# Forget term of the keys as three bf16 rows, forget logits in four column groups, and another order of the first routing steps in a decoder block with experts

## What was changed

Three places. The query's forget term is left out (it is constant along a row of the softmax), and the key's term is written as three bf16 rows for each head, in partitions 0, 32 and 64 onwards; their product has one column of zeros and ones, broadcast, as the stationary side. The eight matmuls of the forget logits go to four groups of 32 columns of the PE array and VectorE adds the four sums. In the routing, tile 0's logits are issued ahead of the last part of the output product, VectorE chooses tile 0's experts ahead of tile 1's residual sum and makes tile 1's second and third bf16 parts itself, and the steps of `ple_project` are spread otherwise.

```diff
-        cum_base = reg_f[:, 0:256]
-        cum_key = reg_f[:, 256:512]
-        cum_q = view(reg_f, 512, 1536, "p (b h t) -> p b h t", b=2, h=2)
+        ones_h = reg_f[0:H, 0:256]
+        cum_key = reg_f[:, 256:384].bitcast(BF16)
...
-            places_free = {E - 2: [("bias_ready", 1), ("scores_done", 8), ("wo_done", NT)],
+            places_free = {E - 2: [("bias_ready", 1), ("cum_parts", 3), ("wo_done", NT)],
...
(GpSimd)
-            pool.wait_ge(s["part_a"], 2 * NT - 1)
-            nc.gpsimd.tensor_tensor(rows_ffn[1], rows_ffn[1], x_parts[:, 1, 0, :],
-                                    ALU.subtract).then_inc(s["part_step"], 1)
-            third_half(pool, nc.gpsimd, 0)
...
(TensorE)
             for k in range(KD):
-                last = nc.tensor.matmul(bank[2][0:H, 0:T], w_f[:, k, :], hnT[:, k, :], start=k == 0, stop=k == KD - 1)
+                g = k % 4
+                last = nc.tensor.matmul(bank[2][32 * g:32 * g + H, 0:T], w_f[:, k, :], hnT[:, k, :], start=k < 4,
+                                        stop=k >= 4, tile_position=(0, 32 * g))
...
-                    pe.wait_ge(s["cum_q_ready"], hp + 1)
                     if u == 0:
+                        pe.wait_ge(s["cum_parts"], 3)
...
-                nc.tensor.matmul(o, cum_q[:, hp % 2, hh, qb * P:(qb + 1) * P], cum_key[:, 0:nk],
+                nc.tensor.matmul(o, head_hot[:, 2 * hp + hh:2 * hp + hh + 1].broadcast_to([P, P]), cum_key[:, 0:nk],
                                  start=False, stop=False)
...
             project_out(1, (2,)).then_inc(s["wo_tiles"], 1)
-            project_out(1, (3,)).then_inc(s["wo_done"], 1)
             pe.wait_ge(router_dma, 32)
             route_logits(0, 0)
+            route_logits(0, 1)
+            project_out(1, (3,)).then_inc(s["wo_done"], 1)
             turn_rows(1, 0, "h_mid", 3)
             turn_rows(1, 1, "h_mid", 4)
-            route_logits(0, 1)
             route_logits(1, 0)
             route_logits(1, 1)
...
-            ple_project(0, ple_steps).then_inc(s["proj_done"], 1)
+            ple_project(0, ple_steps[:2])
...
             last.then_inc(s["rank_done"], 1)
-            ple_project(1, ple_steps[:2])
+            ple_project(0, ple_steps[2:]).then_inc(s["proj_done"], 1)
...
             def first_pass():
-                pe.wait_ge(s["parts_ready"], 3)
+                pe.wait_ge(s["parts_ready"], 2)
                 pe_gather(pe, 0, 0).then_inc(s["first_rows"], 1)
-                ple_project(1, ple_steps[2:3])
+                ple_project(1, ple_steps[:1])
...
-                ple_project(1, ple_steps[3:]).then_inc(s["proj_done"], 1)
+                ple_project(1, ple_steps[1:]).then_inc(s["proj_done"], 1)
...
(ScalarE)
             bf16_part(0, 1, "part_step", 1)
+            route_exp(0)
             act.wait_ge(s["h_mid"], 4)
             square(1, rows_ffn[1])
             bf16_part(1, 0, "normed", NT + 2)
-            route_exp(0)
             bf16_part(1, 1, "part_step", 2)
...
(VectorE)
             nc.vector.tensor_scalar(f_tmp[:, 0, :], bank[2][0:H, 0:T], b_f[:, 0:1], None,
+                                    ALU.add).then_inc(s["f_sum"], 1)
+            for g in range(1, 4):
+                nc.vector.tensor_copy(f_tmp[:, g, :], bank[2][32 * g:32 * g + H, 0:T]).then_inc(s["f_sum"], 1)
+            ...  # three additions of 8 x 256
...
-            (two scalings into cum_base and cum_key, and eight tensor_scalar of 128 x 256 in spread())
+            nc.vector.tensor_scalar(f_tmp[:, 1, :], f_tmp[:, 0, :], -1.0 / SCALE, None,
+                                    ALU.mult).then_inc(s["f_steps"], 1)
+            nc.vector.tensor_copy(cum_key[0:H, :], f_tmp[:, 1, :]).then_inc(s["cum_parts"], 1)
+            nc.vector.tensor_tensor(f_tmp[:, 2, :], f_tmp[:, 1, :], cum_key[0:H, :], ALU.subtract)...
+            second = f_tmp[:, 3, 0:T // 2].bitcast(BF16)
+            nc.vector.tensor_copy(second, f_tmp[:, 2, :]).then_inc(s["f_steps"], 1)
+            nc.vector.tensor_copy(cum_key[32:32 + H, :], f_tmp[:, 2, :]).then_inc(s["cum_parts"], 1)
+            nc.vector.tensor_tensor(cum_key[64:64 + H, :], f_tmp[:, 2, :], second, ALU.subtract)...
...
+            middle_part(0)
+            last_part(0)
+            top(0)
+            choose(0)
             add_mixers(1)
             take_rows(1)
             mean_square(1, 2, NT + 2)
             normalise(1, NT + 2, rows_ffn)
-            top(0)
-            choose(0)
             top(1)
+            middle_part(1)
             choose(1)
+            last_part(1)
```

More of the change, by code:

```diff
@@ L195, in build_block @@
         ones_r = sb("ones_r", [1, P], F32)
-        head_hot = sb("head_hot", [P, H], F32)
+        head_hot = sb("head_hot", [P, H], BF16)
         params_in = sb("params_in", [20, P], F32)
@@ L249, in build_block @@
         names = """pg_high pg_low_p pg_low_v x_high x_low consts params_turned params_ready sumsq mean_sq rstd normed x_turned hnT_ready
-            block_done block_out forget_done f_neg f_exp f_ln f_steps cum_steps cum_q_ready z_ready
+            block_done block_out forget_done f_neg f_exp f_ln f_steps f_sum cum_steps cum_parts z_ready
             conv_step head_scored scores_done row_max probs_exp probs_norm rows_recip probs_turned probsT_ready pv_done attn_ready
@@ L263, in bcast @@
             return ap.unsqueeze(len(ap.shape)).broadcast_to(list(ap.shape) + [n])
-        N_CONST = 21
+        N_CONST = 22
         N_PARAM = 7
@@ L418, in attention_at @@
             return attn_sb[:, u // 2, (u % 2) * P:(u % 2 + 1) * P]
[L420 to L425, removed]
         def over_passes(eng, first, body, last, pairs=E // 2 - 1):
@@ L579, in _ @@
             masked(head_hot[:], ALU.not_equal, 1.0, -32, [[-1, H]], 1)
+            masked(head_hot[:], ALU.not_equal, 1.0, -64, [[-1, H]], 1)
             const(nc.gpsimd.memset(causal_b[:], 0.0))
@@ L1174, in _ @@
             dve.wait_ge(s["consts"], N_CONST)
-            nc.vector.memset(cum_base[0:H, :], 1.0).then_inc(s["cum_steps"], 1)
-            nc.vector.memset(cum_key[32:32 + H, :], 1.0).then_inc(s["cum_steps"], 1)
+            nc.vector.memset(ones_h, 1.0).then_inc(s["cum_steps"], 1)
             def glu(b):
@@ L1204, in _ @@
             nc.vector.tensor_scalar(f_tmp[:, 0, :], bank[2][0:H, 0:T], b_f[:, 0:1], None,
+                                    ALU.add).then_inc(s["f_sum"], 1)
+            for g in range(1, 4):
+                nc.vector.tensor_copy(f_tmp[:, g, :], bank[2][32 * g:32 * g + H, 0:T]).then_inc(s["f_sum"], 1)
+            dve.wait_ge(s["f_sum"], 2)
+            nc.vector.tensor_tensor(f_tmp[:, 0, :], f_tmp[:, 0, :], f_tmp[:, 1, :], ALU.add).then_inc(s["f_sum"], 1)
+            dve.wait_ge(s["f_sum"], 4)
+            nc.vector.tensor_tensor(f_tmp[:, 2, :], f_tmp[:, 2, :], f_tmp[:, 3, :], ALU.add).then_inc(s["f_sum"], 1)
+            dve.wait_ge(s["f_sum"], 6)
+            nc.vector.tensor_tensor(f_tmp[:, 0, :], f_tmp[:, 0, :], f_tmp[:, 2, :],
                                     ALU.add).then_inc(s["f_steps"], 1)
@@ L1213, in _ @@
             dve.wait_ge(s["f_steps"], 4)
-            dve.wait_ge(s["cum_steps"], 2)
-            nc.vector.tensor_tensor_scan(f_tmp[:, 0, :], cum_base[0:H, :], f_tmp[:, 5, :], 0.0, ALU.mult,
+            dve.wait_ge(s["cum_steps"], 1)
+            nc.vector.tensor_tensor_scan(f_tmp[:, 0, :], ones_h, f_tmp[:, 5, :], 0.0, ALU.mult,
                                          ALU.add).then_inc(s["f_steps"], 1)
             dve.wait_ge(s["f_steps"], 5)
[L1218 to L1234, removed]
+            nc.vector.tensor_scalar(f_tmp[:, 1, :], f_tmp[:, 0, :], -1.0 / SCALE, None,
+                                    ALU.mult).then_inc(s["f_steps"], 1)
+            dve.wait_ge(s["f_steps"], 6)
+            nc.vector.tensor_copy(cum_key[0:H, :], f_tmp[:, 1, :]).then_inc(s["cum_parts"], 1)
+            dve.wait_ge(s["cum_parts"], 1)
+            nc.vector.tensor_tensor(f_tmp[:, 2, :], f_tmp[:, 1, :], cum_key[0:H, :],
+                                    ALU.subtract).then_inc(s["f_steps"], 1)
+            dve.wait_ge(s["f_steps"], 7)
+            second = f_tmp[:, 3, 0:T // 2].bitcast(BF16)
+            nc.vector.tensor_copy(second, f_tmp[:, 2, :]).then_inc(s["f_steps"], 1)
+            nc.vector.tensor_copy(cum_key[32:32 + H, :], f_tmp[:, 2, :]).then_inc(s["cum_parts"], 1)
+            dve.wait_ge(s["f_steps"], 8)
+            nc.vector.tensor_tensor(cum_key[64:64 + H, :], f_tmp[:, 2, :], second,
+                                    ALU.subtract).then_inc(s["cum_parts"], 1)
             TAPS_FIRST, TAPS_UNIT = 15, 4
@@ L1249, in softmax @@
                                         ALU.mult).then_inc(s["row_max"], 1)
-                if qb and hp + 2 < 4:
-                    spread(hp + 2)
                 dve.wait_ge(s["probs_exp"], 2 * u + 2)
@@ L1383, in _, with middle_part, last_part @@
             take_rows(0)
[L1384 to L1389, removed]
+            def middle_part(t):
```

(12 more changed lines are left out.)

## The program it belongs to

```python
xn = rmsnorm(h, norm_mix)
q, k, v, f_logit, conv_in, g_attn, g_conv = split(xn @ w_in)
log_f = log_sigmoid(f_logit + b_forget)              # 8 heads
c = cumsum(log_f, axis=1)
s = q @ k.T * scale + c[query] - c[key]              # 8 heads of 64, causal, then softmax
...
h = h + (sigmoid(g_attn) * A + sigmoid(g_conv) * C) @ w_o
xn = rmsnorm(h, norm_ffn)
top_val, top_idx = top_k(xn @ w_router + b_router, 4)    # of 32 experts
gates = softmax(top_val)
h = h + sum over the chosen experts of gate * (((u + 1) * g * sigmoid(1.702 * g)) @ w_down[e] + b_down[e])
h = h + sigmoid(rmsnorm(h, norm_ple) @ w_ple_gate) * (p @ w_ple_proj)
out = rmsnorm(h, norm_final)
```

## Where the time went without the edit

| | before |
|---|---|
| median of 3 executions | 1208.47 us (1207.62 to 1209.38) |
| profiled execution | 1208.55 us |
| its span in the trace | 1206.0 us |
| TensorE busy (matmul) | 1107.6 us, 92% |
| VectorE busy | 268.1 us, 22% |
| ScalarE busy | 150.1 us, 12% |
| DMA | 439.60 MB, 364 GB/s over the span |
| mean granted TensorE clock | 0.992 |

### Profiler output for the unedited kernel

The page is one execution under the profiler, slowest core; times in us unless marked ns, Lnnn a source line. Parts: engine busy times, 40 slices in busy tenths (PEclk is TensorE's granted clock), DMA queues, the critical chain, the costliest instruction groups (busy, mean ns, idle before and its releaser), DMA issues.

```text
span 1206.0 us, 15419 instructions
## 1 busy us (share of the span) xinstructions
PE 1107.6 (92%) x6470; PEld 519.9 (43%) x6470; DVE 268.1 (22%) x571; ACT 150.1 (12%) x326; POOL 27.4 (2%) x40
## 2 busy tenths in 40 slices
PE   8999999999999988888888888888888888888997
PEld 6887787543333333333333333333333333333336
DVE  1854235531111111111111111111111111111136
ACT  2012230210101000000000001000000000000033
POOL 2000000100000000000000000000000000000022
PEclk8999999999999999999999999999999999999999
DMA  9853535469999999999999999999999999999960
GB/s 301 301 173 105 210 121 198 174 260 425 424 432 427 428 430 429 428 427 431 427 428 430 429 428 427 432 427 428 430 429 428 427 432 427 428 429 428 426 283 35
DMA packets 52669, 439.60 MB, mean 364 GB/s; under 512 B 5003, under 2 KB 23971, under 8 KB 27556
## 3 DMA queue, kind: packets, MB, share of 16 engines
q1 hardware_dynamic: 52356, 438.19, 87.4%
q10 hardware_dynamic: 288, 1.05, 0.2%
HBM read 438.17 MB, written 1.05 MB: 364 GB/s over the span
## 4 chain that ended last, share of the span: by engine, by line
DMA 52%; PE 44%; DVE 2%; issue 1%; ACT 1%; SPq 0%; POOL 0%; POOLq 0%; DVEq 0%
DMA ring_low<-in_w_up 51%; PE bank L321 16%; PE bank L651 11%; PE bank L342 5%; PE bank L749 2%; PE bank L769 2%; PE bank L288 1%; PE bank L352 1%; PE bank L679 1%; PE bank L680 1%; PE bank L916 1%; DMA reg_c<-in_conv_w 1%; PE bank L795 0%; PE bank L329 0%; ACT wide L410 0%
## 5 line engine op out<-in xcount | busy, mean ns | idle before, releaser
L321 PE MATMUL bank<-ring_low,wide 128*64 128x512 f32 x2016 | 455.3, 596 | 57.4 <-DMA ring_low<-in_w_up 54.3
L321 PEld LDWEIGHTS bank<-ring_low,wide 128*64 128x64 f32 x2016 | 137.8, 136 | 355.9 <-issue 235.9
L342 PE MATMUL bank<-ring_high,wide 128*64 128x512 f32 x1024 | 226.8, 595 | 21.3 <-ACT wide L410 21.3
L342 PEld LDWEIGHTS bank<-ring_high,wide 128*64 128x64 f32 x1024 | 70.7, 137 | 155.9 <-issue 127.9
L387 DVE TENSOR_SCALAR wide<-bank 128x512 f32<-128x512 f32 x32 | 22.1, 692 | 460.5 <-PE bank L321 460.5
L651 PE MATMUL bank<-hnT,ring_low 128*128 128x256 f32 x512 | 115.3, 386 | 0.8 <-DVE hnT L1155 0.8
L651 PEld LDWEIGHTS bank<-hnT,ring_low 128*128 128x128 f32 x512 | 98.1, 193 | 16.0 <-issue 1.3
L391 DVE TENSOR_SCALAR wide<-bank 128x512 f32<-128x512 f32 x32 | 22.1, 692 | 225.3 <-PE bank L321 225.3
L288 PEld LDWEIGHTS bank<-sel,wide 128*128 128x128 bf16 x1536 | 54.1, 118 | 24.8 <-issue 24.3
L352 PE MATMUL bank<-wide 64*128 64x512 f32 x256 | 63.9, 616 | 0.0
L288 PE MATMUL bank<-sel,wide 128*128 128x64 bf16 x1536 | 57.4, 199 | 0.0
(11 more groups left out here) (215 smaller groups left out, 567.4 us busy)
## 6 DMA issues: line engine op xcount, KB each, us to landing
ring_high<-in_w_down SPq DMA_DIRECT2D x64, 2048.0 KB, 21.8
ring_low<-in_w_up SPq DMA_DIRECT2D x64, 2048.0 KB, 25.6
ring_low<-in_w_gate SPq DMA_DIRECT2D x62, 2048.0 KB, 24.4
ring_low<-in_w_in SPq DMA_DIRECT2D x18, 1024.0 KB, 8.8
wide<-in_w_o SPq DMA_DIRECT2D x2, 2048.0 KB, 13.0
ring_low<-in_w_ple_gate SPq DMA_DIRECT2D x4, 1024.0 KB, 17.2
ring_low<-in_w_attn_out SPq DMA_DIRECT2D x1, 2048.0 KB, 7.5
ring_low<-in_w_conv_out SPq DMA_DIRECT2D x1, 2048.0 KB, 9.1
```

The costliest lines, as they stand in the source:

```text
L321: last = nc.tensor.matmul(dst[n * 64:(n + 1) * 64, :], xT[:, GROUP * c + kk, :], at[:, col + n * HALF:col + (n + 1) * HALF], start=False, ...
L342: last = nc.tensor.matmul(bank_y[n * 64:(n + 1) * 64, :], hT[:, k % 4, (k // 4) * 64:(k // 4 + 1) * 64], ring_slot(slot)[:, kk * D + n * H ...
```

## On the chip

Faster: a run takes 0.57% less time than it did.

| | before | changed |
|---|---|---|
| median | 1208.93 us (1207.62 to 1211.14, 4 runs) | 1202.21 us (1200.08 to 1202.85, 4 runs) |
| ratio, 95% interval | | 0.9943 [0.9925, 0.9961], so 6.9 us less (4.7 to 9.1) |
| profiled execution, its span | 1208.55 us, 1206.0 us | 1202.46 us, 1200.4 us |
| TensorE busy | 1107.6 us | 1098.5 us |
| DMA over the span | 364 GB/s | 366 GB/s |

Faster by 0.57%; the forecast was 1200.7 us. Each ratio is estimated with its interval from all the runs of a kernel, and "x us less" is worked out from it, so it can differ a little from the difference of the two medians.

A forecast was written before the change was run, and what follows sets the result against it. TensorE was taken to bound the kernel until about 240 us, the DMA from 255 through the experts. Savings of 5.5 + 1.7 + 1.3 - 0.7 = 7.8 us gave 1200.7 us, range 1197.3 to 1204.5.

The forecast's parts named there:

- What bounds the front: Ahead of the first expert: TensorE never idle until about 240 us, DMA with room; from 255 us DMA full.
- VectorE's longer forget chain: Forget logits: VectorE's longer preparation ends near 72 us, before TensorE wants it, by an estimate.
- never idle until 240 us: TensorE ahead of the experts: never idle until about 240 us, from 29.94 of 30 us busy at 90 to 120.
- Forget products, 5.5 us: Attention: eight wide float32 products save about 0.43 us each as bf16, eight narrow perhaps 0.3; 5.5 us together.
- Forget logits, 1.7 us: Forget logits: 16 passes cost 3.5 us; column groups should overlap them at least in twos, 1.7 us off.
- Routing, 1.3 us: Routing: tile 1's chain loses GpSimd's slow subtractions and tile 0's choice, so expert 0's gather starts 1.3 us earlier.
- Moved projection steps, 0.7 us back: Two projection steps moved into expert 0's first pass delay later chunks; 0.5 to 1 us may return as a stream gap.
- The first chunk sets the stream: Expert weight stream starts with the first chunk expert 0 frees, at 251.31; bringing it forward shortens the end nearly whole.
- The sum: Whole kernel: 5.5 + 1.7 + 1.3 - 0.7 = 7.8 us saved.

The follow-up runs named there:

- the two front parts: Kernel before plus bf16 forget rows and four column groups for the forget logits, old routing and projection steps; 1196.9 us, run again 1201.16 us.

## Looking back

### Why the prediction was right, and where a step of it was off

The kernel became 6.9 us faster (4.7 to 9.1), 1202.21 us against a forecast of 1200.7. The main cause is TensorE time saved ahead of the experts: the forget products in bf16, 5.35 us by the trace, and the forget logits in column groups, 2.57 us. With the bf16 rows alone the kernel took 1203.29 us against 1209.66, 7.0 us less (4.4 to 9.7); with the column groups alone 1208.15 us against 1209.66, 2.4 us less (0.1 to 4.8); with the new routing order and placing of steps alone 1210.05 us against 1209.66, where the interval allows at most 1.9 us less. Point by point:

- *What bounds the front.* The forecast took TensorE to be the limit until 240 us, with the expert stream starting when expert 0 frees its chunks. This held for the input blocks and attention: TensorE reached the output product 7.55 us earlier and did not wait on the way, as VectorE's longer forget chain ended at 68.1 us (forecast 72) and the first score product came at 88.25. It did not hold for the routing, where TensorE waited for VectorE, 2.86 us before and 2.9 us in all after, so "never idle until 240 us" was read too far from a window at 90 to 120. The last expert still led by 8.00 us.
- *Forget products, 5.5 us.* Right: a wide product gives way to the next after 0.12 us instead of 0.54, a narrow one after 0.06 instead of 0.33; eight of each make 5.5 us, and the lead grew by 5.35.
- *Forget logits, 1.7 us: too small.* The forecast priced the groups as overlapping in twos. The 16 passes went from 3.55 to 0.98 us, 3.6 times faster, 2.57 us. The Trainium skill, "TensorEngine Tiling (Array Packing)", section "When to Use Tiling", gives a stationary side of 32 columns a fourfold column tiling; the trace, with eight columns in each of four groups, comes near it with 3.6.
- *Routing, 1.3 us.* Near in size: 31.38 to 30.25 us from the transposes of `p` to expert 0's first weight product, 1.13 us, in traces whose clock stayed up. The pair of traces before and after shows 2.73 us there, but 1.6 of that is a stretch at half clock of the kernel before (granted 0.94, 0.50, 0.71 at 240 to 246). The 1.13 us are also not all the new order: with the new order and as many projection steps ahead of expert 0 as before it took 30.50 us, 0.88 less, and the two moved steps add only 0.25, as TensorE then waits for VectorE instead. The forecast's reason, that GpSimd's slow subtractions leave the chain, fits: before, VectorE's scan of 128x32 took 2.17 us while GpSimd subtracted beside it, and in the changed kernel 0.28. That the one delays the other is likely from this and not shown.
- *Moved projection steps, 0.7 us back: too small.* The two steps, put between expert 0's gate and up products, delay the up chunks by 1.71 us (8.40 to 10.11 us behind the first gate chunks, in all three traces with this placing), and the DMA, which had been full since the first gate chunk, ran at 383 and 344 GB/s for 8 us where it had shown 426 to 434. So the routing part as a whole loses 0.6 us. With the new order but only one step between expert 0's gate and up products, the whole stretch took 30.50 + 8.40 us with the clock up against 30.25 + 10.12, 1.5 us less, and that kernel ran in 1199.63 us against 1209.66 and 1200.18 against 1209.06.
- *The first chunk sets the stream.* This is the step that missed. The first chunks came 10.28 us earlier and the end of the stream 8.00. Before, the fourth pair of chunks was issued 29.6 us after the first (251.31 to 280.92), and the three pairs ahead of it are 12.6 MB, by an estimate 29.4 us of DMA at 428 GB/s. So up to expert 1's gate product the stream is fed just in time, and what holds TensorE up there comes off the lead; in the changed kernel the fourth pair came 31.3 us after the first. A stretch at half clock there does the same: with the column groups alone the lead went from 1.91 to 0.26 us at expert 1's gate product and was still 0.26 at the last chunks.
- *The sum.* With the measured terms it is 5.35 + 2.57 + 1.13 - 1.71 = 7.3 us, beside a forecast of 7.8: two terms were off by about a microsecond each, in opposite directions, so that the sum came so close is in part luck. The measured 6.9 us and, on another chip, 0.993 (0.991 to 0.995, 8.4 us) lie on both sides of it.

What remains open: the kernel with only the two front parts took 1196.9 us on one chip (ratio 0.9897) and 1201.16 us on another (0.9944). In both its traces the first block took 27.89 us, so that block doesn't explain the difference. In the two profiled executions, 1195.84 and 1198.43 us, 2.2 of the 2.6 us lie in the tail, where the same two VectorE subtractions took 3.07 and 5.58 us and TensorE waited 0.97 and 3.18 us behind them; why they differ was not settled. That the front parts alone are at least as fast as the whole change is likely from the 0.6 us above and from 1196.9 against 1202.02 us on one chip, but of those 5.1 us 2.4 lie ahead of the first differing line, 2.0 of them in the first block's clock, and how the rest divides was not settled. Runs of the same mean granted clock lie closer: at 0.995 the kernel with the two front parts took 1197.75 and 1198.43 us and the changed one 1198.87, at 0.990 they took 1203.93 and 1201.92 to 1202.12, which speaks for the execution rather than the code as the larger part.

### What to carry to other kernels

Price a matmul by the distance to the next start and not by the length in its row: by that measure the float32 product of 256 columns cost 0.54 us and its bf16 substitute 0.12. In a stream that is fed by releases, follow the second and third release as well as the first; two steps moved behind the first release brought 0.25 us and cost 1.71. And compare the same stretch in several traces before a difference is given to an edit: here one fall of the clock (1.6 us) was worth more than the whole reordering (1.13).

### What the runs showed of the hardware that was not expected

- TensorE's granted clock falls to its half level (1.2 of 2.4 GHz) for some microseconds at places that differ between executions of the same code. One kernel's first block of 128 passes took 29.61 us in one trace and 27.89 in another; the granted clock of 10 to 20 us was 0.55 and 0.83. The Trainium skill, "TensorE: Matmul & The Clock Gate", section "What's actually happening", calls the number of slow matmuls at the start run-variable; these traces agree, and show the same of later stretches.
- In these traces the idle time ahead did not decide it. After 2.86 us of idle in the routing the clock fell in the kernel before (0.94, 0.50, 0.71 at 240 to 246), and after 2.85 us at the same place it stayed at 1.00 in both traces of the kernel with the two front parts. In a second trace of the changed kernel it fell to a mean of 0.72 at 268 to 274 with TensorE busy for 6.00 of 6.00 us; the last idle stretch, 0.69 us, had ended at 257.4. At expert 1's gate product such a fall cost 1.6 to 1.7 us (21.2 to 22.9 from the up chunks to the next gate chunks).
- Four groups of eight stationary columns in float32 overlapped 3.6 times (16 passes in 0.98 us from start to start, against 3.55 in one group), although each product shows as two passes.
- A broadcast stationary side (one bf16 column read 128 times) cost nothing that can be seen: its products with 128 columns gave way after 0.06 us, the plain bf16 ones after 0.05.
- The same VectorE instruction took very different times with GpSimd at work beside it. A scan of 128x32 took 2.17 us beside a GpSimd subtraction and 0.28 without one, and two subtractions of 128x512 at the end of the kernel took 3.07 us in one execution and 5.58 in another of the same code, both with GpSimd busy.
